# Raw far tiles, with the rms factor and the shift entering at the evictions, and the modulation scale made ahead of the shift

### Which function is being tuned?

```python
ada = jax.nn.silu(c) @ w_ada[l] + b_ada[l]
shift, scale, gate = jnp.split(ada[:, None, :], 3, axis=-1)
h = rms_norm(x, g_pre[l]) * (1.0 + scale) + shift
proj = h @ w_in[l]
(p_in, p_gate, q, k, v, gla_gate, lr_f, lr_b, bg_pool, bg_gla) = jnp.split(proj, split_idx, axis=-1)
...
la_f = jax.nn.log_sigmoid(lr_f @ gk_up_fwd[l] + gk_bias_fwd[l]) / GLA_GATE_NORMALIZER
la_b = jax.nn.log_sigmoid(lr_b @ gk_up_bwd[l] + gk_bias_bwd[l]) / GLA_GATE_NORMALIZER
o_f = gla_chunked(q, k, v, la_f, True)
o_b = jnp.flip(gla_chunked(jnp.flip(q, 1), jnp.flip(k, 1), jnp.flip(v, 1), jnp.flip(la_b, 1), False), 1)
o = rms_norm((o_f + o_b).astype(x.dtype), gla_norm_g[l]).reshape(b, s, GLA_VALUE_WIDTH)
...
```

### What does the change do?

The far tiles are split as they are loaded, without the rms factor. The factor and the shift enter when products are taken out of the accumulators: `scale_keys` (keys times factor plus key shift) and the log decay's first step (logits times factor plus `gk_bias`). `gk_bias` is now the loaded bias plus a product of the low-rank shift, made for each block by `logit_shift` and `shift_bias`, ahead of that block's first gate product. The multiplication of the keys by their decay becomes an operation of GpSimd, in a buffer `kd` of its own. The pieces of `w_ada` for the scale are loaded first and go straight through TensorE; those for the shift are loaded after the key weights and summed on VectorE. The products of tiles 0 and 1 stand ahead of the shift's, and the key shift behind it. The split low-rank weights of the own tokens are made at the end of the far stage. Lines left out are marked "...".

```diff
+            for n in range(4):
+                load_ada(2 * n + 1)
+            sp.dma_start(wlr_in[:, :, :], wlr_d).then_inc(wlr_loaded, 16)
+            load_xt(0)
+            for i in range(KT // 2):
+                load_wk(i)
+            load_xt(1)
+            load_gk(0)
+            load_ada(0)
             load_stats(0)
...
+            load_ada(2)
+            load_bias(0)
+            load_ada(4)
             load_stats(1)
...
             load_stats(2)
-            load_wk(0)
-            load_wk(1)
-            load_wk(2)
-            load_wk(3)
+            load_xr(0)
             load_stats(3)
-            load_xr(0)
             load_stats(4)
...
-                    sp.wait_ge(z_ready, 2 * b)
-                sp.dma_start(gk_bias[:, :], row_spread(gkb_d[b], P)).then_inc(bias_loaded, 16)
+                    sp.wait_ge(bias_ready, b)
+                sp.dma_start(bias_in[:, :], row_spread(gkb_d[b], P)).then_inc(bias_loaded, 16)
...
+                if n == 0:
+                    pe.wait_ge(c_ready, 1)
+                pe.wait_ge(ada_loaded[2 * n + 1], 16)
+                for m in range(2):
+                    for i in range(KT):
+                        last = pe.matmul(ps[:, M_BANK[0], 2 * n + m:2 * n + m + 1], ada_w[2 * n + 1][:, i, P * m:P * m + P],
+                                         c_act[:, i:i + 1], start=(i == 0), stop=(i == KT - 1))
+                last.then_inc(scale_columns, 1)
+            def shift_column(n):
+                pe.wait_ge(ada_summed, KT * n + KT)
                 for m in range(2):
                     for e in range(2):
-                        last = pe.matmul(ps[:, M_BANK[0], 2 * n + m:2 * n + m + 1], ada_acc[:, n, e, P * m:P * m + P],
+                        last = pe.matmul(ps[:, M_BANK[0], KT + 2 * n + m:KT + 2 * n + m + 1], ada_acc[:, n, e, P * m:P * m + P],
                                          ones[:, 0:1], start=(e == 0), stop=(e == 1))
...
+                last.then_inc(shift_columns, 1)
+            def low_rank_shift():
+                pe.wait_ge(shift_ready, 1)
+                pe.wait_ge(wlr_loaded, 16)
                 for k in range(KT):
...
+                    last = pe.matmul(ps[0:6 * RANK, M_BANK[1], 0:1], wlr_in[:, k, :],
+                                     h_shift[:, k:k + 1], start=(k == 0), stop=(k == KT - 1))
+                last.then_inc(lr_shift_done, 1)
+            def key_shift():
                 for k in range(KT):
...
-                last.then_inc(lr_shift_done, 1)
...
+                    last = pe.matmul(ps[:, M_BANK[0]], h_shift[:, k:k + 1].broadcast_to([P, P]), wk_in[:, k, :], start=(k == 0), stop=(k == KT - 1))
                 last.then_inc(k_shift_done, 1)
+            def logit_shift(b):
+                if b == 0:
+                    pe.wait_ge(lr_shift_ready, 1)
+                else:
+                    pe.wait_ge(z_ready, 2 * b)
+                pe.wait_ge(gk_ready, b + 1)
+                pe.matmul(ps[:, bias_bank(b)], lr_shift_split[:, 0:1].broadcast_to([P, P]), gk_split[:, :],
+                          start=True, stop=True).then_inc(bias_done, 1)
             def spread_rstd(t):
                 w = width(t)
...
                 pe.matmul(ps[:, Z_BANK, 0:w], ones[0:w, :], diag[0:w, 0:w], start=True, stop=True).then_inc(rb_ready, 1)
...
                 bank = ps[:, K_BANK[t % 2]]
                 if t >= 2:
-                    pe.wait_ge(kd_ready, t - 1)
+                    pe.wait_ge(kd_scaled, t - 1)
                 for k in range(KT):
                     if t == 0:
                         pe.wait_ge(wk_ready, k + 1)
                     pe.matmul(bank, h_hi[t % 2][:, k, :], wk_hi[:, k, :], start=(k == 0), stop=False)
                     pe.matmul(bank, h_hi[t % 2][:, k, :], wk_lo[:, k, :], start=False, stop=False)
-                    pe.matmul(bank, h_lo[t % 2][:, k, :], wk_hi[:, k, :], start=False, stop=False)
-                if t == 0:
-                    pe.wait_ge(k_shift_ready, 1)
-                    pe.wait_ge(consts_made, 7)
-                pe.matmul(bank, two_rows[:, :], k_shift[:, :], start=False, stop=True).then_inc(k_done, 1)
+                    last = pe.matmul(bank, h_lo[t % 2][:, k, :], wk_hi[:, k, :], start=False, stop=(k == KT - 1))
+                last.then_inc(k_done, 1)
             def gate_logits(t):
                 pe.wait_ge(lr_ready, t + 1)
                 pe.wait_ge(gk_ready, t // 2 + 1)
-                pe.wait_ge(xt_normed, t + 2)
+                if t >= 2 and t % 2 == 0:
+                    pe.wait_ge(bias_ready, t // 2 + 1)
+                elif t % 2:
+                    pe.wait_ge(z_ready, t)
+                if t == FAR - 1:
+                    pe.wait_ge(xt_normed, 1)
                 pe.matmul(ps[:, Z_BANK], lr_split[:, :], gk_split[:, :], start=True, stop=True).then_inc(z_done, 1)
...
             pe.wait_ge(consts_round, 3)
-            shift_part_row(0)
-            spread_rstd(0)
-            scale_column(0)
-            shift_part_row(1)
-            spread_rstd(1)
-            scale_column(1)
-            shift_part_row(2)
-            shift_part_row(3)
-            turn_shift()
-            scale_column(2)
-            scale_column(3)
+            for n in range(4):
+                scale_column(n)
+            low_rank(0)
+            keys(0)
+            gate_logits(0)
+            low_rank(1)
+            keys(1)
+            for n in range(4):
+                shift_column(n)
             low_rank_shift()
-            key_shift(range(2))
-            low_rank(0)
-            key_shift(range(2, 4))
-            for it in range(ROUNDS):
+            logit_shift(0)
+            key_shift()
+            for it in range(1, ROUNDS):
                 if it == FAR:
                     suffix(it - 1)
                     spread_rstd(it + 1)
+                if it % 2 == 0 and it < FAR:
+                    logit_shift(it // 2)
                 for n in m_before(it):
                     far_product(n)
                 if it < FAR:
                     gate_logits(it)
-                if it == 0:
-                    key_shift(range(4, KT))
-                if 1 <= it < FAR:
+                if it < FAR:
                     suffix(it - 1)
-                if it < FAR:
+                if 2 <= it < FAR:
                     keys(it)
                 if it + 1 < FAR:
                     low_rank(it + 1)
                 for n in m_behind(it):
                     far_product(n)
-                if it + 2 < FAR + 1:
+                if it + 2 == FAR:
                     spread_rstd(it + 2)
...
+                    act.wait_ge(k_shift_done, 1)
+                act.activation(kw_hi[t % KW][:, :], kd[:, :], ACT.Copy).then_inc(kw_hi_ready, 1)
+            def spread_wlr(dst, src, done):
+                act.activation(dst[:, :, 0:6 * RANK], src[:, :, :], ACT.Copy).then_inc(done, 1)
+            def split_low_rank(t):
+                act.wait_ge(lr_done, t + 1)
+                if t >= 1:
+                    act.wait_ge(z_done, t)
+                act.activation(lr_split[:, :], ps[:, R_BANK, 0:P], ACT.Copy).then_inc(lr_hi_ready, 1)
+            split_h(0)
+            act.wait_ge(wlr_multiplied, 1)
+            spread_wlr(wlr, wlr_scaled, wlr_hi_ready)
+            for i in range(KT):
+                act.wait_ge(wk_loaded[i // 4], 32)
+                act.activation(wk_hi[:, i, :], wk_in[:, i, :], ACT.Copy, scale=h_scale[:, i:i + 1]).then_inc(wk_hi_ready, 1)
+                if i == 3:
+                    split_low_rank(0)
+            split_gk(0)
+            split_h(1)
             sum_squares(0)
             sum_squares(1)
...
+            act.wait_ge(lr_shift_done, 1)
+            act.activation(lr_shift[0:6 * RANK, :], ps[0:6 * RANK, M_BANK[1], 0:1], ACT.Copy)
+            act.activation(lr_shift_split[0:6 * RANK, :], ps[0:6 * RANK, M_BANK[1], 0:1], ACT.Copy).then_inc(lr_shift_hi, 1)
+            act.wait_ge(k_shift_done, 1)
+            act.activation(k_shift[:, :], ps[:, M_BANK[0]], ACT.Copy).then_inc(k_shift_ready, 1)
             sum_squares(2)
...
             sum_squares(3)
-            act.wait_ge(lr_shift_ready, 1)
...
                 before = list(m_before(it))
-                if it < FAR:
-                    act.wait_ge(lr_done, it + 1)
-                    if it >= 1:
-                        act.wait_ge(z_done, it)
-                    act.activation(lr_split[:, :], ps[:, R_BANK, 0:P], ACT.Identity, bias=lr_shift[:, :]).then_inc(lr_hi_ready, 1)
+                if 1 <= it < FAR:
+                    split_low_rank(it)
                 if it == FAR:
+                    act.wait_ge(lr_done, FAR)
+                    spread_wlr(wlr_own, wlr_in, wlr_hi_ready)
                     decay(it - 1)
                     split_kw(it - 1)
                     split_xn(it - 1)
                 if 1 <= it and it + 1 < HALO_TILE - 1:
                     split_h(it + 1)
-                if it == 0:
-                    split_wk(range(2, KT))
```

(150 more changed lines are left out.)

124 lines of the change are left out of this document (31 added, 93 removed).

### What does the profiler show before the change?

How to read it: one execution, slowest core, us unless ns; L and a number is a source line. 1 busy time by engine, 2 the same in 40 slices (tenths; PEclk the granted TensorE clock), 3 DMA queues, 4 the chain that set the end, 5 groups by cost and what they waited for, 6 DMA issues and landing times.

```text
span 616.3 us, 10522 instructions; the slowest of 8 cores (614.3 to 616.3 us)
## 1 busy us (share of the span) xinstructions
PE 540.0 (88%) x3390; PEld 473.7 (77%) x3390; DVE 435.9 (71%) x581; ACT 326.9 (53%) x494; POOL 242.8 (39%) x167
## 2 busy tenths in 40 slices
PE   3787879999989999977858999998999997999993
PEld 1353658777777777755758989998999997999993
DVE  1464678888787888777999586656555689758753
ACT  2325657676767676453584752336666643434331
POOL 1005216474747474463760641395000336723000
PEclk9787989999999999988978999999999998999997
DMA  8996143434333433350424213453233575696501
GB/s 244 334 280 220 69 137 104 137 104 138 104 135 105 136 116 95 135 178 1 154 69 161 85 65 137 145 198 99 110 136 137 205 245 181 216 323 220 185 1 70
DMA packets 19686, 91.04 MB, mean 148 GB/s; under 512 B 3232, under 2 KB 3232, under 8 KB 12848
## 3 DMA queue, kind: packets, MB, share of 16 engines
q1 hardware_dynamic: 18768, 85.12, 41.5%
q0 software_dynamic: 576, 4.19, 2.1%
q10 hardware_dynamic: 288, 1.05, 0.6%
HBM read 89.30 MB, written 1.05 MB: 147 GB/s over the span
## 4 chain that ended last, share of the span: by engine, by line
PE 62%; DVE 12%; issue 9%; ACT 7%; DMA 7%; POOL 2%; DVEq 1%; ACTq 0%; SPq 0%; POOLq 0%
PE ps L729 12%; PE ps L731 11%; PE ps L730 11%; DMA xs<-xr 5%; PE ps L615 3%; PE ps L614 3%; PE ps L616 3%; DVE w_lo L1353 2%; PE ps L668 2%; PE ps L670 2%; PE ps L669 2%; DVE m_sum L1366 2%; PE ps L604 2%; DMA ada_w<-ada 1%; PE ps L829 1%
## 5 line engine op out<-in xcount | busy, mean ns | idle before, releaser
L1353 DVE TENSOR_TENSOR w_lo<-stage,w_hi 128x1024 fp32r<-128x1024 f32 x82 | 126.1, 1563 | 49.4 <-ACT w_hi L996 49.2
L996 ACT ACTIVATE w_hi<-stage 128x1024 fp32r<-128x1024 f32 x82 | 85.1, 1055 | 103.4 <-PE ps L731 94.8
L729 PE MATMUL ps<-h_own_hi,w_hi 128*128 128x256 f32 (+1 forms) x384 | 111.6, 291 | 8.3 <-DVE w_lo L1353 7.2
L730 PE MATMUL ps<-h_own_lo,w_hi 128*128 128x256 f32 (+1 forms) x384 | 110.2, 287 | 0.0
L1716 POOL TENSOR_TENSOR m_sum<-m_sum,m_part 128x512 f32<-128x512 f32 x63 | 84.3, 1351 | 65.8 <-ACT m_part L1005 65.7
L731 PE MATMUL ps<-h_own_hi,w_lo 128*128 128x256 f32 (+1 forms) x384 | 110.2, 287 | 0.0
L729 PEld LDWEIGHTS ps<-h_own_hi,w_hi 128*128 128x128 f32 x384 | 74.4, 194 | 9.3 <-issue 9.2
L731 PEld LDWEIGHTS ps<-h_own_hi,w_lo 128*128 128x128 f32 x384 | 74.5, 194 | 0.0
L730 PEld LDWEIGHTS ps<-h_own_lo,w_hi 128*128 128x128 f32 x384 | 74.2, 193 | 0.1
L1005 ACT ACTIVATE m_part<-ps,scale_bwd 128x512 f32<-128x512 f32 x56 | 38.1, 685 | 38.3 <-DVE m_sum L1366 30.9
L668 PE MATMUL ps<-kw_hi,xn_hi 128*128 128x512 f32 x112 | 45.7, 408 | 7.8 <-ACT m_part L1005 7.8
(11 more groups left out here) (261 smaller groups left out, 1429.0 us busy)
## 6 DMA issues: line engine op xcount, KB each, us to landing
stage<-chunks SPq DMA_DIRECT2D x41, 1024.0 KB, 5.7
xs<-xr SPq DMA_DIRECT2D x17, 512.0 KB, 5.6
ada_w<-ada SPq DMA_DIRECT2D x8, 1024.0 KB, 14.6
xt<-xt SPq DMA_DIRECT2D x16, 512.0 KB, 7.0
xr_s<-xr SPq DMA_DIRECT2D x13, 512.0 KB, 4.5
gate_w<-ada POOLq DMA_DIRECT2D x4, 1024.0 KB, 7.5
gk_in<-gk SPq DMA_DIRECT2D x9, 256.0 KB, 6.0
wk_in<-wk SPq DMA_DIRECT2D x4, 512.0 KB, 23.7
```

Source lines behind the costliest of these rows:

```text
L729: pe.matmul(bank, lhs[0], rhs[0], start=first, stop=False)
L730: pe.matmul(bank, lhs[0], rhs[1], start=False, stop=False)
L996: act.activation(w_hi[n % 2][:, :, cols], stage[n % STAGES][:, :, cols], ACT.Copy).then_inc(chunk_hi, 1)
L1353: dve.tensor_tensor(w_lo[n % 2][:, :, cols], stage[n % STAGES][:, :, cols], w_hi[n % 2][:, :, cols].bitcast(F32), ALU.subtract).then_inc(c ...
```

### How fast was the old version?

| | before |
|---|---|
| median of three runs, us | 624.45 |
| the profiled execution's own time, us | 617.87 |
| its span on the slowest core, us | 616.3 |
| PE, DVE, ACT, POOL busy, share of the span | 88%, 71%, 53%, 39% |
| PE, DVE, ACT, POOL busy in 90 to 120 us, us of 30 | 28.54, 25.55, 20.40, 16.83 |
| DMA share and GB/s in 0 to 25 us | 0.89, 276 |
| DMA share and GB/s in 25 to 50 us | 0.98, 304 |
| first gate product (PE L627) starts, us | 55.80 |
| last state products of the far stage: PE idle before suffix sum, before last key product, us | 2.02, 2.40 |

### What was predicted before the run?

TensorE is 95% busy in the far tiles, but a loop through every engine keeps its order. Terms: -4 (TensorE) + 9 (pairs) + 5 (start) + 1 (end) = +11 us on 624.45; predicted 635 us, range 618 to 647.

### Did it help?

New time over old: 1.0975, so slower.

The kernel after takes 681.37 us (median of four runs, 679.88 to 691.39) against 624.84 us: 1.0975 times the time before, 95% interval 1.0905 to 1.1044. The profiled execution spans 677.4 us against 616.3 us.

The account below looks back on a forecast made before the run.

Parts of the forecast that it names:

- the key split late behind GpSimd: Far rounds: the keys' decay waits behind two GpSimd additions of 1.29 us, so splits of keys and x come 2.4 us later.
- the bias wanted ahead of the gate product: Every second far round: bias load issued behind the x split, landing 6.3 us after issue; gate product near 178, not 176.1.
- The rounds: Far rounds: -4 us for TensorE's saved work over 12 rounds, +9 us for +1 to +2 us on each of six pairs.
- the start: Up to the third tile's gate product: 88 us against 83.39, put at +5 us.
- TensorE's saved products: Far rounds: key-shift product (0.23 us) and rms-factor spread (about 0.15) go, half a bias product returns; about 0.3 us a round, -4 us.
- a lighter TensorE and VectorE: Far rounds: VectorE loses a 1.2 us multiply; the faster case removes TensorE's 0.6 us waits; 611 us; over 1% faster, chance 0.20.
- ScalarE's first Abs: Start: shift, key shift, squares, a load and squares in series; last scale and shift weights near 47 us; 67 us against 63.68.
- From the Abs to that gate product: Start: first Abs to the third tile's gate product, 19.7 us before; the bias load makes it about 21.
- Keys of two tiles: Start: keys of two tiles move under the loading but didn't bound; in the faster case they shorten the start by 5 us.
- The end: End of the stage: the last key split waits for GpSimd, adding about 1 us.

### Why was the prediction wrong?

Slower was right, and so were the two mechanisms named for the rounds: the key split late behind GpSimd, and the bias wanted ahead of the gate product. The size was wrong: 635 us (618 to 647) was forecast, 681.37 measured. Two terms failed. The rounds were put at 5 us in all and cost 31.0, and the start was put at 5 us and cost 25.7.

**Main cause.** The change put work behind waits in three ordered queues. The largest, 25.8 of the 61.1 us, is one move: the keys' multiplication by their decay, put on GpSimd. It waits there behind an addition, and ScalarE, which splits the product next, stands idle 2.25 to 2.38 us in each round from tile 4 on. With that multiplication back on VectorE the kernel took 657.11 us instead of 681.37, and the last far gate product came 25.8 us sooner (24.5 by the medians of the eight cores). The kernel before, given only this move, had its last gate product 28.5 us later, and its fastest executions went from 619.08 to 649.34 us. Second comes ScalarE's queue at the start, behind the key shift: with two squares moved ahead of it the last far gate product came 15.1 us sooner (12.8 by the medians). Third is the bias load: issued first in its round, it gave 7.1 us (7.5).

**What a far round costs.** The prediction gave two rounds together 1 to 2 us more, less 0.6 us for TensorE's saved products. They took 5.8 us more (36.6 against 30.8). The length of the key split's delay was right, 2.4 us forecast and 2.37 measured. The failed step is that it was charged once per two rounds, through the next bias load, while a lighter TensorE and VectorE were to give back the rest. It counted in each of the two rounds: with the decay back on VectorE two rounds took 32.1 us, so 4.5 of the 5.8 us are the move's. Part of that goes through TensorE's clock, which was 0.93 from 120 to 280 us after the change and 0.99 before it and with the decay back. With the move alone in the kernel before, every second round took 19.4 us where the granted clock stayed at 1.00, 20.0 to 20.2 at 0.92 and 21.0 to 21.1 at 0.85, so the clock made about 1 us of two rounds there. The bias makes 0.7 us of the 5.8, by the run with it loaded first; some 0.6 us stay. VectorE's split of x, stretched from 1.28 to 2.25 us in every second round, shows no price of its own: with the move alone in the kernel before, such rounds with and without the stretch were equally long at the same clock.

**TensorE's saving.** 4 us were credited for the key-shift product and the spread of the rms factor. They did not appear: with the decay back on VectorE and the bias loaded first, two rounds still took 31.3 us, against 30.8 before. TensorE was 95% busy before the change (92% of 150 to 180 us in that run), yet its idle time sits at the gate product, which waits for the low-rank split of ScalarE and VectorE, and now for the bias addition behind it. That fewer products only lengthen this wait is the likely reading; no run takes the products away alone.

**The bias ahead of the gate product.** This was rightly seen as a new wait (1.26 us on VectorE in a middle round, 4.94 us ahead of the third tile), but as the main one in the rounds it was mis-sized. Loading it first won 3.7 us before tile 2 and 3.4 us in all rounds together.

**The start.** The prediction put ScalarE's first Abs at 67 us; it came at 84.22 (before: 63.68). The chain was named rightly from the shift on, but its links were too short, and it was timed by the landing of the weights. The scale's products, which had no term, took 27.4 us on TensorE; their last weights had landed at 18.5 us. So the scale was ready only at 36 us, and VectorE began the shift's sums at 47.80 us, behind the weight splits, to end them at 60.5, though three of their four pieces of weights had landed by 44.0 us. TensorE made the scale's products at the pace of its lower clock, 0.214 us apart; at the 0.114 us that the shift's had later at a granted clock of 1.00, the 128 would take 14.6 us, an estimate. The key shift took 9.7 us of TensorE in one block; before, its products took 10.3 us together, but half of them ran while ScalarE still had weight splits and loads to wait for, and the prediction counted too little of it. Behind it stood a copy, squares, a load and squares, 7.4 us (76.84 to 84.22), while the Abs's own input was ready at 69.05 us. With the squares moved ahead and the key shift copied a round later, the Abs came at 68.92 us and the third tile's gate product 14.3 us sooner (12.5 by the medians of the cores). From the Abs to that gate product 24.8 us passed, where 21 were forecast and 19.7 had passed before; the late bias is in them. Keys of two tiles were indeed ready early; no gain from them shows.

**The end.** About 1 us was forecast; 4.4 us came behind the last gate product (3.9 by the medians of the cores). Its cause stays open.

**What stays open.** With the decay back on VectorE, the bias loaded first and the squares moved ahead, an undisturbed core had its last gate product 12.2 us later than before the change: 7.6 of it at tile 2, where the first Abs is 5.7 us later, and 4.5 in the rounds. Most of the 4.5 us lies in the rounds that end at the gate product of an even tile: between tiles 8 and 12 they take 17.4 us, against 16.7 before, and the others 13.8 against 13.6 (medians of the cores). There VectorE's bias addition of 0.69 us stands between the low-rank split and the gate product. That it is the cause was not tried.

### What carries over to other kernels?

Where five engines pass one tile round a loop, the busiest engine's load does not give the price of a change: take the loop's path, and ask in which queue the moved operation will stand, since each wait it makes is paid in every round. An idle engine is a good place for an operation only if it is idle at the moment the operand is ready. At a start, see what stands behind the last long product in a strictly ordered queue: here two squares and a copy in another order were worth 13 to 15 us.

### What did the runs show of the hardware?

VectorE's split of x into its low part, reading two buffers, took 1.28 us alone and 2.25 us when GpSimd's addition ran from 207.06 to 208.36 us; it started at 207.20, behind the addition's start, and ended 1.1 us after the addition. That is nearly as if it had not moved until then. In the kernel before the two met the other way round: VectorE's split started first, at 166.17 us, and took 1.29 us, and GpSimd's addition was the one stretched:

```profile
166.23 2.38 POOL L1732 TENSOR_TENSOR acc<-acc,la 128x512 f32<-128x512 f32 x1 [1.36 <-DVE la L1418]
```

The Trainium skill, page "SBUF — State Buffer", section "SBUF: two separate sides", says that VectorE with two inputs in the memory and GpSimd take a shared pair of ports as an exclusive lock for a whole instruction; by that rule, the trace agrees.

The scale's products on TensorE, 128 steps of one column without a pause, came 0.214 us apart. The shift's products of the same form took 2.73 us for 24 (0.114 apart) in a stretch with a granted clock of 1.00, and 1.84 us for 8 (0.21 apart) at 0.50. In the kernel before, eight such products took 1.71 us at 20.55 us, where the clock is 0.50, and 0.95 us at 27.54, where it is 1.00. So the scale's products went at the pace of the lower level, 1.2 GHz. A view of the profile prints 1.00 for the first 45 us all the same, and that is no measurement: the trace has no clock entry before 45.09 us, where the first one begins, at 1.00, and a view gives 1.00 for a stretch without an entry. The products of the keys show the change at that place: they start 0.43 us apart up to 44.90 us and 0.23 us apart from 45.23 us on. TensorE had 27.4 us of one-column products behind it without leaving the lower level, then 3.4 us of idleness, and rose in the keys' products.
